# A fifth late landing place for weights, a split second key-value weight, and identity turns in the opening

## The edit

- Opening, TensorE: `keep_busy(n)` writes n transposes of the identity to bank 5, 24 in all: 8 in the middle of the first `ada_rows`, 6 before and 6 after the first `ada_cols`, 4 after the second tile's turn.
- Opening, ScalarE and VectorE: the halves of the second key-value piece are converted between the second halves of the first two tiles instead of behind both; one mask (of the first context tile) is made before them instead of after.
- End: a tenth slot, over the own tile's parts, takes piece N_WV after the last `rg` projection; the loads of the other late pieces each move one place in the ring. The cast of piece N_WV + 6 stands before the second head's squares. x is loaded behind all weights.

```diff
@@ -74,8 +74,8 @@
 
 
 
-SLOTS = 9
-LATE_FROM = {4: 4, 7: 4, 5: 8, 8: 8}
+SLOTS = 10
+LATE_FROM = {9: 2, 4: 4, 7: 4, 5: 8, 8: 8}
 KV_SLOTS, RQ_SLOTS = (6, 0), (2, 1, 3, 2)
 
 
@@ -231,10 +231,12 @@
         with ExitStack() as a:
             b_scale = sb(a, "b_scale", [2, D])
             b_shift = sb(a, "b_shift", [P, D])
+        with ExitStack() as a:
+            late_own = raw_lo(a, "w9", [P, HALF])
         own_hi = sb(held, "own_hi", [P, KT, P], F32R)
         own_raw, own_lo = raw_lo(held, "own", [P, KT, P])
         own = [own_hi, own_lo]
-        w, ada_w = {}, []
+        w, ada_w = {9: (None, late_own[1], late_own[0])}, []
         for s in range(3):
             ada_w.append(ada_over(held, s))
             w[s] = slot(held, f"w{s}")
@@ -352,10 +354,10 @@
             return w[SLOT[n]][2][:]
 
         def w_in_of(n):
-            return w_in[6 if SLOT[n] == 8 else SLOT[n]]
+            return ada_in[0] if SLOT[n] == 9 else w_in[6 if SLOT[n] == 8 else SLOT[n]]
 
         def loads_of(n):
-            return LOAD_NO[n] + (2 if SLOT[n] == 8 else 1)
+            return LOAD_NO[n] + (2 if SLOT[n] in (8, 9) else 1)
 
         def w_high(n):
             return w[HI_SLOT[n]][0][:]
@@ -400,7 +402,7 @@
         brow_in, nw_in, norms_in = sem("brow_in"), sem("nw_in"), sem("norms_in")
 
         lg_act, lg_dve, slot_lg, mask_exp, mask_done = (sem(n) for n in ("lg_act", "lg_dve", "slot_lg", "mask_exp", "mask_done"))
-        w_in, w_lo_pool, w_lo_dve = sems("w_in", SLOTS - 1), sem("w_lo_pool"), sem("w_lo_dve")
+        w_in, w_lo_pool, w_lo_dve = sems("w_in", 8), sem("w_lo_pool"), sem("w_lo_dve")
         w_hi, w_used, kvw_hi, kvw_lo, kvw_free = sem("w_hi"), sem("w_used"), sem("kvw_hi"), sem("kvw_lo"), sem("kvw_free")
         c_spilled = sems("c_spilled", CT)
         x_in, rope_in_s = sems("x_in", 3), sems("rope_in", 2)
@@ -545,7 +547,9 @@
 
             def load_w(n):
                 name = STREAM[n][0]
-                if SLOT[n] in LATE_FROM and PREV[n] is None:
+                if SLOT[n] == 9 and PREV[n] is None:
+                    wait_used(sp, N_RG + 2 * RG_SIDES - 1)
+                elif SLOT[n] in LATE_FROM and PREV[n] is None:
                     sp.wait_ge(op_unit, T + LATE_FROM[SLOT[n]])
                 elif n == N_KV + 1:
                     sp.wait_ge(ada_used, ADA_SEQ.index(2) + 1)
@@ -650,11 +654,12 @@
                     load_hn(m + HN)
                 if m in SIDE_AT and SIDE_AT[m] + 3 < N_WV:
                     load_w(SIDE_AT[m] + 3)
-            for n in range(N_WV, NS):
+                if m == T + LATE_FROM[9]:
+                    load_w(N_WV)
+            for n in range(N_WV + 1, NS):
                 load_w(n)
-                if n == N_WV + 6:
-                    sp.wait_ge(op_unit, UNITS)
-                    sp.dma_start(x_own[:], tokens[0]).then_inc(x_own_in, 16)
+            sp.wait_ge(op_unit, UNITS)
+            sp.dma_start(x_own[:], tokens[0]).then_inc(x_own_in, 16)
             for ch in range(2):
                 sp.wait_ge(res_done, ch + 1)
                 sp.dma_start(out[:, ch * W:(ch + 1) * W], res[:, ch * W:(ch + 1) * W]).then_inc(stored, 16)
@@ -870,11 +875,11 @@
             act.wait_ge(slot_lg, 1)
             mask_heads(mask_of(0), 0, lambda h: log_gamma[:, 0, h:h + 1], None)
             mask_heads(mask_b[:, 0, :], 1, lambda h: log_gamma[:, 1, h:h + 1], None)
+            mask_slot(mask_of(XT), XT - 1)
             for i in range(2):
+                hi_kvw(N_KV + 1, i)
                 high_x(i, 1)
-            for half in range(2):
-                hi_kvw(N_KV + 1, half)
-            mask_ctx(0)
+            mask_slot(mask_b[:, 1, :], XT - 1 + CT)
 
             def query(ch):
                 wait_used(act, N_RQ + 2 * ch + 1)
@@ -1177,10 +1182,11 @@
             high_late(3, 4, 5)
             squares_y(0)
             root_y(0)
+            high_late(6)
             squares_y(1)
             root_y(1)
             high_y(0)
-            high_late(6, 7, 8)
+            high_late(7, 8)
             squares_y(2)
             high_late(9)
             root_y(2)
@@ -1352,12 +1358,12 @@
             mask_logs()
             ada_sum(1)
             ada_col(1)
-            for i in range(2):
-                raw_x(i, 1)
-            for i in range(2):
-                low_x(i, 1)
-            for half in range(2):
-                lo_kvw(N_KV + 1, half)
+            raw_x(0, 1)
+            lo_kvw(N_KV + 1, 0)
+            low_x(0, 1)
+            raw_x(1, 1)
+            lo_kvw(N_KV + 1, 1)
+            low_x(1, 1)
             def low_rq(ch):
                 dve.wait_ge(rqT_hi, ch + 1)
                 dve.tensor_tensor(flat(rqT[1][:, 4 * ch:4 * ch + 4, :]), ps[:, 2 + ch, :],
@@ -1737,6 +1743,10 @@
                 turn([turned_x(i)[:, k, :] for k in range(KT)],
                      [xh[j % 3][:, k * P:(k + 1) * P] for k in range(KT)]).then_inc(x_turned, 1)
 
+            def keep_busy(n):
+
+                turn([ps[:, 5, 0:P]] * n, [ident[:]] * n)
+
             def ada_rows(m):
 
                 n = ADA_SEQ[m]
@@ -1752,6 +1762,8 @@
                     g = k % 4
                     ins = pe.matmul(ps[COLS * g:COLS * (g + 1), bank, :], c_wide[:, k, :], ada_block(n)[:, k, :],
                                     start=k < 4, stop=k >= 4 and (g > 0 or n < 2))
+                    if m == 0 and k == 3:
+                        keep_busy(8)
                 if n >= 2:
                     pe.wait_ge(brow_in, 16)
                     ins = pe.matmul(ps[0:COLS, bank, :], inj[:], b_scale[:, (n - 2) * W:(n - 1) * W], start=False, stop=True)
@@ -1797,8 +1809,11 @@
 
             turn_x(0)
             ada_rows(0)
+            keep_busy(6)
             ada_cols(0)
+            keep_busy(6)
             turn_x(1)
+            keep_busy(4)
             kv_half(0, 0)
             ada_rows(1)
             kv_quarter(1, 0, 0)
```

## What the kernel has to compute

```python
shift, scale, gate = adaln_params(c, w_ada, b_ada)
hx = rms_norm(x, norm_w) * (1 + scale[:, None]) + shift[:, None]
hc = rms_norm(ctx, norm_w) * (1 + scale_c) + shift_c
px = hx @ w_in
ret_k, ret_v, att_k, att_v, ret_q, ret_g, att_q, att_g, mg_ret, mg_att = split_cols(px, IN_SPLITS)
y_ret = retention_branch(ret_q, kx, vx, ret_g, log_gamma, ctx_states)
y_att = gqa_block_attention(qxa, k_all, v_all) * jax.nn.silu(att_g)
y = jax.nn.sigmoid(mg_ret) * (y_ret @ w_o_ret) + jax.nn.sigmoid(mg_att) * (y_att @ w_o_att)
x_new = x + gate[:, None] * (y @ w_out)
```

## The kernel as it stood

| What | Value |
|---|---|
| median of 3 executions | 458.27 us (457.6 to 458.53) |
| profiled execution, time | 458.17 us |
| its span on the slowest core (6) | 456.4 us |
| spans of cores 0 to 7 | 453.9, 451.6, 452.5, 453.6, 453.3, 455.5, 456.4, 451.7 us |
| mean granted TensorE clock of the cores | 0.994 to 1.000 |
| TensorE matmul busy | 423.5 us (93%) |
| VectorE, ScalarE, GpSimd busy | 301.8, 283.7, 166.6 us |
| DMA moved | 90.21 MB, mean 198 GB/s |

### One profiled run, no edit

How to read it: one execution, slowest core, us unless ns; L and a number is a source line. 1 busy time by engine, 2 the same in 40 slices (tenths; PEclk the granted TensorE clock), 3 DMA queues, 4 the chain that set the end, 5 groups by cost and what they waited for, 6 DMA issues and landing times.

```text
span 456.4 us, 5349 instructions; the slowest of 8 cores (451.6 to 456.4 us)
## 1 busy us (share of the span) xinstructions
PE 423.5 (93%) x2070; PEld 336.7 (74%) x2070; DVE 301.8 (66%) x299; ACT 283.7 (62%) x391; POOL 166.6 (37%) x109
## 2 busy tenths in 40 slices
PE   1787999999989999999988999899999999999986
PEld 1246777778869888887867986686888888868764
DVE  0345553789884299479767544479765655998985
ACT  2456997467564584461789945779735650977650
POOL 2000002172697339336045710449658690000000
PEclk9998999999999999999999999999999999999999
DMA  7989555045757103512683564584475576999931
GB/s 187 344 263 349 170 199 199 31 137 230 257 216 243 54 0 111 203 55 64 221 307 105 180 219 176 206 277 161 147 233 171 148 291 205 318 341 337 352 152 46
DMA packets 18191, 90.21 MB, mean 198 GB/s; under 512 B 2411, under 2 KB 3947, under 8 KB 9206
## 3 DMA queue, kind: packets, MB, share of 16 engines
q1 hardware_dynamic: 16992, 89.08, 56.8%
q10 hardware_dynamic: 1174, 0.79, 0.7%
HBM read 87.24 MB, written 2.62 MB: 197 GB/s over the span
## 4 chain that ended last, share of the span: by engine, by line
PE 66%; DVE 14%; ACT 10%; DMA 5%; issue 4%; SPq 0%; ACTq 0%; DVEq 0%
PE ps L1702 48%; PE ps L2045 11%; DMA w_raw<-stream_dram 5%; DVE w_lo L1215 5%; PE ps L1714 4%; ACT w_hi L771 4%; PE ps L1753 1%; DVE p_lo L1596 1%; ACT soft L1066 1%; DVE own_raw L1283 1%; DVE w_lo L1221 1%; DVE opT_raw L1575 1%; DVE opT_raw L1566 1%; DVE xs L1285 1%; ACT v_hi L1060 0%
## 5 line engine op out<-in xcount | busy, mean ns | idle before, releaser
L771 ACT CAST w_hi<-w_raw 128x2048 fp32r<-128x2048 f32 x56 | 106.4, 1910 | 14.5 <-PE ps L1702 7.4
L1215 DVE TENSOR_TENSOR w_lo<-w_raw,w_hi 128x2048 fp32r<-128x2048 f32 x43 | 108.3, 2538 | 7.4 <-ACT w_hi L771 7.3
L678 POOL TENSOR_TENSOR w_lo<-w_raw,w_hi 128x2048 fp32r<-128x2048 f32 x13 | 62.1, 4776 | 124.3 <-ACT w_hi L771 124.3
L1702 PE MATMUL ps<-w_hi,own_hi 128*128 128x512 f32 x120 | 48.7, 406 | 3.0 <-DVE w_lo L1215 1.4
L1702 PE MATMUL ps<-w_lo,own_hi 128*128 128x512 f32 x120 | 46.9, 391 | 0.0
L1702 PE MATMUL ps<-w_hi,own_lo 128*128 128x512 f32 x120 | 46.8, 390 | 0.0
L754 POOL TENSOR_TENSOR hn_lo<-hn_raw,hn_hi 128x512 fp32r<-128x512 f32 x20 | 33.6, 1700 | 24.8 <-ACT hn_hi L1131 24.8
L1702 PE MATMUL ps<-w_hi,hx_hi 128*128 128x512 f32 x80 | 34.2, 427 | 3.7 <-DVE w_lo L1221 2.3
L1702 PE MATMUL ps<-w_hi,hx_lo 128*128 128x512 f32 x80 | 32.9, 412 | 0.0
L1702 PE MATMUL ps<-w_lo,hx_hi 128*128 128x512 f32 x80 | 32.7, 409 | 0.0
L1702 PE MATMUL ps<-qp_hi,hx_hi 128*128 128x512 f32 (+1 forms) x88 | 32.6, 371 | 0.0
(11 more groups left out here) (254 smaller groups left out, 988.3 us busy)
## 6 DMA issues: line engine op xcount, KB each, us to landing
w_raw<-stream_dram SPq DMA_DIRECT2D x62, 1024.0 KB, 6.8
ada<-ada_dram SPq DMA_DIRECT2D x8, 1024.0 KB, 18.1
xh<-tokens_dram SPq DMA_DIRECT2D x10, 512.0 KB, 6.5
hn_raw<-tokens_dram SPq DMA_DIRECT2D x16, 256.0 KB, 3.6
c_rows<-xh SPq DMA_DIRECT2D x2, 512.0 KB, 3.5
cT_rows<-xh SPq DMA_DIRECT2D x2, 512.0 KB, 4.6
xs<-cT_rows SPq DMA_DIRECT2D x2, 512.0 KB, 4.6
hn_raw<-c_rows SPq DMA_DIRECT2D x4, 256.0 KB, 5.8
```

Source lines behind the costliest of these rows:

```text
L678: pool.tensor_tensor(w[SLOT[n]][1][:], w_raw(n), w_high(n).bitcast(F32), ALU.subtract).then_inc(w_lo_pool, 1)
L771: act.copy(w_high(n), w_raw(n)).then_inc(w_hi, 1)
L1215: dve.tensor_tensor(w[SLOT[n]][1][:], w_raw(n), w_high(n).bitcast(F32), ALU.subtract).then_inc(w_lo_dve, 1)
L1702: ins = pe.matmul(out, stat[a], mov[b], start=start and k == 0 and i == 0, stop=stop and k == len(terms) - 1 and i == 2)
```

## On the chip

New time over old: 0.9923, so faster.

The changed kernel took 454.17 us (median of 7, 452.51 to 456.8) against 458.33 us (median of 7, 457.6 to 458.67). The ratio is 0.9923, interval 0.9904 to 0.9941: faster by 0.8%. In a later session it came to 0.9937 (0.9913 to 0.996).

A forecast was written before the change was run, and what follows sets the result against it. The prediction saw the opening bound by TensorE's waits and half-speed matmuls, the end by full DMA engines and busy VectorE. It summed 458.3 - 3.5 (opening) - 1.2 (end) = 453.6 us, 8 times in 10 between 451.3 and 456.8.

The forecast's parts named there:

- The gain of the opening: Opening: core 6 could gain 5.4 us, but the time, set by the slowest core, some 3.5 us.
- the last stage's term: End of the kernel: one more megabyte ahead brings later weights 3.1 us earlier; 1.2 us taken as gain, VectorE limiting it.
- the split of the second key-value weight: Opening: converting the second weight half between the tiles' halves removes about 1.3 us of TensorE's 2.34 us wait.
- the identities fill both idles of the opening: Opening, core 6: identities hold TensorE's clock high, so two half-speed matmul stretches give back 2.8 and 1.8 us.
- The identities in the first idles: Opening, core 6: identities keep the clock high for the first 12 matmuls, which took 5.49 us, giving back 2.8 us.
- The identities' own cost: Opening: identities sit in waits for DMA and VectorE and should delay the path by at most 0.5 us.
- The limit by the third x tile: Opening, core 3: its 2.98 us wait for that tile stays, so it gains only about 1.5 us, becoming among the slowest.
- The feared way to a slower kernel: Opening: clock stays low, identities delay first sum and converted tile 1.5 us, fuller DMA queue gives nothing: 459.8 us; slower 0.06.

## Afterwards

### Why the prediction was right, and where it was not

The prediction was 453.6 us with a range of 451.3 to 456.8; 454.17 us was measured, and 456.12 us in the second session. The direction and the size were right. The gain of the opening was put down to the wrong part of the change, the limit on it was misread, and the last stage's term rested on half a cause; that the sum came out within 0.6 us is in part luck.

**The main cause: the split of the second key-value weight.** Alone it took the kernel from 458.81 to 455.32 us, ratio 0.993 (0.9905 to 0.9956), as much as everything together (0.9923 and 0.9937, measured twice). Before, VectorE scaled both tiles and made both tiles' low parts before it touched the second weight piece, and TensorE idled up to 2.3 us behind the third x tile's turn (its eight 128x128 transposes). The first weight half is now converted between, and with the split alone the first tile's second half began after an idle of 0.5 to 0.7 us. The stretch from the start of the third tile's turn to the end of the fourth's fell from 7.6 to 5.7 us on the mean core.

**The step that failed: the identities fill both idles of the opening.** The prediction saw half-speed matmuls behind two idles, 2.8 us too long behind the first and 1.8 us behind the second, and gave both to the identities; the split was to save 1.3 us of waiting. But no identity stands in the second idle, between the second `ada_cols` and the first tile's second half, and with the identities alone five of eight cores still ran half-speed matmuls behind it. The split shortened that idle from 2.1 us or more to 1.5 us or less on 28 of 32 cores, and with it half-speed matmuls followed on 1 core of 32, against 26 of 32 without it. So the 1.8 us belonged to the split, beside the 1.3 us that the prediction gave it: 3.1 us together, where the stretch from the third tile's turn to the fourth's end was 8.8 us on the slowest core before and 5.8 us with the split alone.

**The identities in the first idles** do what was said, but not on every core. Five or more of the 11 distances between the first 12 key-value matmuls were at half speed on 5 of 24 cores in three profiled executions with them, and on 36 of 40 in the five without them. Here is the changed kernel on core 5, the one of its eight cores where it failed (timeline of TensorE, then windows: busy us of PE, PEld, DVE, ACT, POOL, granted clock, DMA share, GB/s), and then core 3, which waited longer and was fast:

```profile
20.99 1.69 PE L1720 MATMUL ps<-ident,xh 128*128 128x128 f32 x8 [2.33 <-DMA xh<-tokens_dram]
22.47 1.06 PE L1720 MATMUL ps<-ident 128*128 128x128 f32 x4
24.30 0.79 PE L1708 MATMUL ps<-w_hi,hx_hi 128*128 128x512 f32 x1 [0.77 <-DVE hx_lo L1305]
24.89 0.63 PE L1708 MATMUL ps<-w_lo,hx_hi 128*128 128x512 f32 x1
25.32 0.63 PE L1708 MATMUL ps<-w_hi,hx_lo 128*128 128x512 f32 x1
```

```profile
20.00:24.00 4.00, 2.54 (x12) 2.14 (x12) 3.49 (x5) 1.94 (x3) 0.00 (x0) 0.67 1.01 372
24.00:28.00 4.00, 3.70 (x9) 2.93 (x10) 2.29 (x8) 3.09 (x5) 0.00 (x0) 0.50 1.02 266
```

```profile
21.75 1.97 PE L1720 MATMUL ps<-ident,xh 128*128 128x128 f32 x8 [2.99 <-DMA xh<-tokens_dram]
24.67 0.40 PE L1708 MATMUL ps<-w_lo,hx_hi 128*128 128x512 f32 x1
24.90 0.39 PE L1708 MATMUL ps<-w_hi,hx_lo 128*128 128x512 f32 x1
```

The clock had been up (six identities in 0.88 us at 16.40 us) and fell just after the wait for the second x tile. All eight cores of the changed kernel wait 1.3 to 3.0 us there, at most 0.8 us in the trace of the kernel before: TensorE comes to that tile sooner (the first sum starts at 16.8 us in the mean, against 18.6), and part of the won time is spent in that wait. The granted clock fell on its five cores that waited 1.98 us or more and stayed up on the three that waited 1.29 to 1.55 us. Over all three traces with identities it fell on the 12 cores that waited 1.98 to 3.11 us and stayed up on the 11 that waited 0.82 to 1.80 us; the last core did not wait there, and its clock fell in an idle of 2.1 us just ahead of the matmuls. On eight of the 12 the clock was back at most 1.2 us after the first key-value matmul, and on four only 3.6 to 5.3 us after it: with the one that idled later, these are the five slow cores. Why the clock came back earlier on some is not shown. As the time is that of the slowest of eight cores, one failing core is enough: the identities alone gave 0.9986 (0.9961 to 1.0012), and the change without them 0.9938 against 0.9923 and 0.9937 with them in two other sessions. In the mean span they are worth 1.6 us alone and 1.2 us beside the split. Whether they move the metric at all stays open within these intervals.

The Trainium skill, in TensorE: Matmul & The Clock Gate, section Part 1: The HAM clock gate, gives the two levels as 1.2 and 2.4 GHz and the distance of 512-column matmuls as 426.7 ns at the lower one. By that rule, the trace agrees: 24.89 to 25.32 us is 0.43 us, with the granted clock at 0.50. For the upper level it states 215.7 ns; this kernel's starts are 0.227 us apart there (36 matmuls in 8.18 us), and the measurement decides.

**The identities' own cost** was put at 0.5 us of delay at most. The first key-value matmul began at 23.74 us before and 23.93 us after in the mean of the cores: 0.2 us.

**The limit by the third x tile** was misread from one core. The prediction saw core 3 wait 2.98 us for that tile, let it gain only 1.5 us and become one of the slowest, and cut the opening's 5.4 us to 3.5 for it. By these terms of its own the gain would have been 4.3 us (core 3's lead of 2.8 and its gain of 1.5), so the 3.5 was a guess below them. But the late tile belongs to the execution and not to core 3: the third tile landed there at 36.73 us before and at 34.75 us after, and the core gained 2.7 us in the opening. In the mean of the cores it landed between 34.4 and 35.3 us in all eight traces, with and without the change, and on single cores between 32.4 and 38.9 us. In the trace of the change without identities the slowest core was one that waited 3.23 us for it, so the limit is real; it falls on a core that is not known beforehand. The ends of the opening drew together, from 41.8 to 45.5 us before to 38.7 to 41.0 us after, mainly by the split: with it alone they stood at 39.8 to 42.0 us, with waits of at most 0.7 us for the third tile. The slowest core gained 4.4 us there and the mean 3.0. Of the measured 4.2 us, 3.2 remain for the opening once the last stage's 1.0 is taken off; 3.5 had been predicted.

**The last stage** was put at 1.2 us and gave 1.0 us in the mean of the cores (61.00 to 60.01 us); in the time itself it cannot be told from nothing, as these parts alone gave a ratio of 0.998 (0.9952 to 1.0009). The reason given, weights that land earlier, is half of it. In the kernel before, ScalarE cast the seventh late weight behind the second head's squares and root and the first head's cast, and TensorE waited 1.08 us for its low part on the core that was slowest; in the changed kernel the wait is 0.25 us. Core 6, before and then after:

```profile
407.47 0.47 PE L1702 MATMUL ps<-w_hi,yrT_hi 128*128 128x512 f32 x1 [1.08 <-DVE w_lo L1215]
...
399.62 0.47 PE L1708 MATMUL ps<-w_hi,yrT_hi 128*128 128x512 f32 x1 [0.25 <-DVE w_lo L1221]
```

The order on ScalarE did that: with the cast moved and nothing else changed, the wait was 0.23 to 0.25 us too, but only four of eight cores kept the gain, while the last stage of the other four took 60.8 to 61.7 us. With the fifth landing place and the x load behind all weights, all eight stand at 60.0 us. So the cast makes the gain, and these two together secure it against late weights; the two were not tried apart, and which of them does it stays open. The late x load does no harm: on core 1, x landed 14.3 us after its issue at 417.1 us, and VectorE first needed it at 444.9 us.

The windows of the last stage, changed kernel, core 6, show that the DMA engines now finish early:

```profile
395.00:410.00 15.00, 14.75 (x68) 11.87 (x67) 14.10 (x14) 11.06 (x11) 0.00 (x0) 1.00 1.01 345
410.00:425.00 15.00, 14.35 (x68) 11.57 (x66) 12.83 (x11) 10.43 (x11) 0.00 (x0) 1.00 1.00 340
425.00:440.00 15.00, 13.06 (x57) 9.51 (x56) 13.02 (x11) 7.08 (x6) 0.00 (x0) 1.00 0.11 38
```

The DMA share from 425 us on is 0.11, against 0.84 before on this core, most of it because the whole core runs some 7 us earlier in this execution (7 of the 15 us of the window, 0.47 of the difference of 0.73). TensorE and VectorE are as full as they were.

**The feared way to a slower kernel**, a clock that stays low while the identities delay the first sum and the first converted tile by 1.5 us, did not come: seven of eight cores had at most one half-speed distance in the first 12 matmuls, the first sum started 1.8 us earlier in the mean, and the first key-value matmul 0.2 us later.

### What to carry to other kernels

Where a wait lets TensorE's clock fall, count the wait and the slow matmuls behind it as one cost, and look first for an order of the other engines' work that shortens the wait; identity transposes as a filler held the clock across DMA waits of up to 1.8 us here and not across those of 2 us or more, and whether it was back when the matmuls began differed from core to core. When the time is that of the slowest of eight cores, ask of each step on how many cores it works: a gain in the mean of the cores can leave the time where it was. And when a change has several parts, look for the one that only reorders an engine's queue: here a cast moved three places ahead gave the last stage's microsecond on half of the cores, and needed the data to land earlier on the other half.

### What the hardware showed that was not expected

The granted clock in the windows read 1.00 in the kernel before on core 6 while its matmuls ran at half speed:

```profile
24.00:30.00 6.00, 5.29 (x12) 3.80 (x12) 2.69 (x9) 4.68 (x10) 0.00 (x0) 1.00 0.91 250
```

These 12 matmuls took 5.49 us, the pace of 1.2 GHz. Later in the same execution the window from 41 to 47 us read 0.72 for a mixture of both paces. In the first 30 us the distance of the matmuls' starts was the safer clock.

The same program met different clocks on the eight cores of one execution: before the change the first 12 matmuls were at full speed on three cores and at half speed for six to ten of their distances on five, with idles just ahead of them that differed by half a microsecond at most (0.94 to 1.39 us). One step earlier they did differ: the five had waited 0.33 to 0.80 us for the second x tile, and the three had not. Over the five traces without identities, all 35 cores that waited for that tile, 0.18 to 1.81 us, had five or more half-speed distances, and of the five that did not wait only one had. That the wait is the cause is not shown. The turn of the second x tile, on core 0 (fast) and core 6 (slow) of the kernel before:

```profile
20.98 1.91 PE L1714 MATMUL ps<-ident,xh 128*128 128x128 f32 x8
...
21.34 1.97 PE L1714 MATMUL ps<-ident,xh 128*128 128x128 f32 x8 [0.51 <-DMA xh<-tokens_dram]
```
